# Start of a trunk layer on one core: the first channel products placed among the modulation products of one trunk layer

### Which function is being tuned?

```python
mod = silu(c) @ w_mod + b_mod            # prompt rows use c_ctx; w_mod is 1024 x 6144
sh1, sc1, g1, sh2, sc2, g2 = split(mod, 6)
u = rmsnorm(x, norm1_g) * (1 + sc1) + sh1
z = u @ w_in                             # w_in is 1024 x 5120
xr, xv, xg, ga, gb = split(z, 5)         # widths of 1024 each
y_a = rglru_branch(xr, ...)              # width-4 conv, gates, two scans
y_b = conformer_branch(xv, xg, ...)      # xv * sigmoid(xg), depthwise conv of 31 taps, layernorm, silu
merged = sigmoid(ga) * (y_a @ w_rnn_out) + sigmoid(gb) * (y_b @ w_conv_out)
x = x + g1 * (merged @ w_out)
v = rmsnorm(x, norm2_g) * (1 + sc2) + sh2
x = x + g2 * ec_moe(v, ...)              # 16 experts, then a final rmsnorm
```

### What does the change do?

- TensorE: the transposes of the tokens now stand among the chunks of the first modulation third. The six channel products of the first pass leave the loop: products 0 and 1, second modulation third, products 2 and 3, last third, products 4 and 5, with the turns of the thirds after products 2 and 4. The loop makes gates of pass i and channel products of pass i+1, three times, and the last gates follow it.
- Tokens are copied out of PSUM unscaled into `uT`, and scaled and shifted in place once the first third has given its columns. Scaling and splitting go by pairs of the eight channel tiles, and the first product waits for each pair, not for all.
- Loads: the first two blocks of `w_in` are asked for ahead of the second third, the third block ahead of the last third.
- The PSUM banks of the thirds and of their turns are others; the reciprocal of the norm on VectorE no longer waits for the vectors' transposes. The order of the small work on ScalarE and VectorE follows.
- One more hunk, left out of the diff below, creates the semaphores `xt_sample` and `xt_prompt`.

```diff
--- before.py
+++ after.py
@@ -64,7 +64,8 @@
 GATE_BANKS = (4, 0, 6, 2)
 MOE_SLOTS = [0, 1, 2, 3, 4, 5]
 MOD_BUFS = 7
-MOD_BANKS = (4, 5, 4)
+MOD_BANKS = (4, 6, 2)
+MOD_TURN_BANKS = (7, 7, 3)
 
 
 class Steps:
@@ -456,10 +459,13 @@
 
             for t in range(NT):
                 eng.dma_start(xr[:, t, :], x_prompt if t == 0 else x_sample[t - 1]).then_inc(x_loaded, 16)
-            for n in range(2 * KD):
+            for n in range(KD):
                 load_mod(n)
-            for kind in range(3):
-                load_a(0, kind)
+            load_a(0, 0)
+            load_a(0, 1)
+            for n in range(KD, 2 * KD):
+                load_mod(n)
+            load_a(0, 2)
             for n in range(2 * KD, 3 * KD):
                 load_mod(n)
             eng.dma_start(wr[:, :, :], w_router).then_inc(wr_loaded, 16)
@@ -645,30 +651,25 @@
             eng.wait_ge(r_ready, 1)
             for t in range(NT):
                 eng.activation(xn1[:, t, :], xr[:, t, :], ACT.Copy, scale=rstat[:, 3, t:t + 1]).then_inc(xn1_ready, 1)
+            for k in range(KD):
+                eng.wait_ge(xt_turned, k + 1)
+                eng.activation(uT[:, k, 0:NP], ps[:, 2 * (k % 2) + 1, 0:NP], ACT.Copy).then_inc(xt_prompt, 1)
             copy_mod(0)
-
-            def ut_part(k):
-
-                eng.wait_ge(xt_turned, k + 1)
-                eng.activation(uT[:, k, 0:NP], ps[:, 2 * (k % 2) + 1, 0:NP], ACT.Identity,
-                               scale=a1[:, k, 0:1], bias=modc[:, k, 0:1]).then_inc(ut_prompt, 1)
-
-            eng.wait_ge(a12_ready, 1)
-            for k in range(KD):
-                ut_part(k)
-            eng.wait_ge(ut_sample, KD)
-            eng.wait_ge(ut_prompt, KD)
-            for h in range(2):
-                eng.activation(u_hi[:, 4 * h:4 * h + 4, :], uT[:, 4 * h:4 * h + 4, :], ACT.Copy).then_inc(u_hi_ready, 1)
-
-            eng.wait_ge(cols_ready, 1)
-            lam = cols[:, C_TAB + 8 * G_LAM:C_TAB + 8 * G_LAM + 16]
-            step.did(eng.activation(sp[:, 0, :], lam, ACT.Abs))
-            step.wait()
-            eng.activation(sp[:, 1, :], sp[:, 0, :], ACT.Exp, scale=-1.0).then_inc(exp_lam_ready, 1)
-            copy_mod(1)
-            step.restart()
-            eng.wait_ge(consts_ready, 4)
+            eng.wait_ge(xt_prompt, KD)
+            eng.wait_ge(xt_sample, KD)
+
+            def u_prompt(j):
+
+                for k in (2 * j, 2 * j + 1):
+                    eng.activation(uT[:, k, 0:NP], uT[:, k, 0:NP], ACT.Identity, scale=a1[:, k, 0:1], bias=modc[:, k, 0:1])\
+                        .then_inc(ut_prompt, 1)
+
+            def u_high(j):
+
+                eng.wait_ge(ut_sample, 2 * j + 2)
+                eng.wait_ge(ut_prompt, 2 * j + 2)
+                eng.activation(u_hi[:, 2 * j:2 * j + 2, :], uT[:, 2 * j:2 * j + 2, :], ACT.Copy).then_inc(u_hi_ready, 1)
+
             def a_high(i, kind, first=False):
 
                 eng.wait_ge(wa_loaded[kind], i * 16 + 16)
@@ -760,10 +761,29 @@
                 step.restart()
 
             a_high(0, 0, first=True)
+            eng.wait_ge(a12_ready, 1)
+            u_prompt(0)
+            u_prompt(1)
+            u_high(0)
+            u_prompt(2)
+            u_high(1)
+            u_prompt(3)
+            u_high(2)
+            u_high(3)
             a_high(0, 1, first=True)
+
+            eng.wait_ge(cols_ready, 1)
+            lam = cols[:, C_TAB + 8 * G_LAM:C_TAB + 8 * G_LAM + 16]
+            step.did(eng.activation(sp[:, 0, :], lam, ACT.Abs))
+            step.wait()
+            eng.activation(sp[:, 1, :], sp[:, 0, :], ACT.Exp, scale=-1.0).then_inc(exp_lam_ready, 1)
+            step.restart()
+            a_high(0, 2, first=True)
+            eng.wait_ge(consts_ready, 4)
+            copy_xr(0)
+            copy_mod(1)
             copy_mod(2)
-            a_high(0, 2, first=True)
-            copy_xr(0)
+            eng.wait_ge(mod_used, 3 * KD)
             first_tap(0)
             with eng.Fori(0, 3) as i:
                 act_channels(i, False)
@@ -943,7 +963,7 @@
             def mod_columns(i):
 
                 eng.wait_ge(mod_turned, i + 1)
-                src = ps[:, 7, :].rearrange("p (q j r) -> p j q r", q=4, j=4)
+                src = ps[:, MOD_TURN_BANKS[i], :].rearrange("p (q j r) -> p j q r", q=4, j=4)
                 bias = cols[:, 16 * i:16 * i + 16].rearrange("p (j q) -> p j q", j=4)
                 for s in range(2):
                     ins = eng.tensor_tensor(modc[:, 16 * i:16 * i + 16, s].rearrange("p (j q) -> p j q", j=4), src[:, :, :, s], bias,
@@ -960,21 +980,45 @@
                 eng.wait_ge(a12_ready, 1 if v == 1 else 2)
 
             inverse_root(ssq_ready, NT, ms_ready, root_ready, 0, NT)
+            eng.wait_ge(root_ready, 1)
+            eng.reciprocal(rstat[:, 3, :], rstat[:, 2, :]).then_inc(r_ready, 1)
+            for k in range(KD):
+                eng.wait_ge(xt_turned, k + 1)
+                eng.tensor_copy(uT[:, k, NP:N], ps[:, 2 * (k % 2), :]).then_inc(xt_sample, 1)
             eng.wait_ge(cols_turned, 1)
             eng.tensor_copy(cols[:, 0:C_TAB + 8 * G_NLAM], ps[:, 6, 0:C_TAB + 8 * G_NLAM]).then_inc(cols_ready, 1)
-            eng.wait_ge(root_ready, 1)
-            eng.reciprocal(rstat[:, 3, :], rstat[:, 2, :]).then_inc(r_ready, 1)
+            eng.wait_ge(cols_ready, 1)
             mod_columns(0)
             modulated(a1, 1, C_N1)
-            for k in range(KD):
-                eng.wait_ge(xt_turned, k + 1)
-                eng.tensor_scalar(uT[:, k, NP:N], ps[:, 2 * (k % 2), :], a1[:, k, 1:2], modc[:, k, 1:2], ALU.mult, ALU.add)\
-                    .then_inc(ut_sample, 1)
-            for h in range(2):
-                eng.wait_ge(u_hi_ready, h + 1)
-                eng.tensor_tensor(u_lo[:, 4 * h:4 * h + 4, :], uT[:, 4 * h:4 * h + 4, :], u_hi[:, 4 * h:4 * h + 4, :].bitcast(F32),
+            eng.wait_ge(xt_sample, KD)
+
+            def u_sample(j):
+
+                for k in (2 * j, 2 * j + 1):
+                    eng.tensor_scalar(uT[:, k, NP:N], uT[:, k, NP:N], a1[:, k, 1:2], modc[:, k, 1:2], ALU.mult, ALU.add)\
+                        .then_inc(ut_sample, 1)
+
+            def u_low(j):
+
+                eng.wait_ge(u_hi_ready, j + 1)
+                eng.tensor_tensor(u_lo[:, 2 * j:2 * j + 2, :], uT[:, 2 * j:2 * j + 2, :], u_hi[:, 2 * j:2 * j + 2, :].bitcast(F32),
                                   ALU.subtract).then_inc(u_split, 1)
 
+            def a_low(i, kind):
+                eng.wait_ge(a_hi_ready, i * 3 + (kind + 1))
+                eng.tensor_tensor(a_lo[:, kind, :, :], wa(kind), a_hi[kind % 2][:, :, :].bitcast(F32), ALU.subtract)\
+                    .then_inc(a_split, 1)
+
+            u_sample(0)
+            a_low(0, 0)
+            u_low(0)
+            u_sample(1)
+            u_sample(2)
+            u_low(1)
+            u_sample(3)
+            u_low(2)
+            u_low(3)
+            a_low(0, 1)
 
             lam = cols[:, C_TAB + 8 * G_LAM:C_TAB + 8 * G_LAM + 16]
             nlam = cols[:, C_TAB + 8 * G_NLAM:C_TAB + 8 * G_NLAM + 16]
@@ -1002,16 +1046,10 @@
             step.wait()
             step.did(eng.tensor_scalar(lam, s, RG_C, None, ALU.mult))
             eng.tensor_scalar(nlam, s, -RG_C, None, ALU.mult).then_inc(decay_ready, 1)
+            a_low(0, 2)
             mod_columns(1)
             step.restart()
 
-            def a_low(i, kind):
-                eng.wait_ge(a_hi_ready, i * 3 + (kind + 1))
-                eng.tensor_tensor(a_lo[:, kind, :, :], wa(kind), a_hi[kind % 2][:, :, :].bitcast(F32), ALU.subtract)\
-                    .then_inc(a_split, 1)
-
-            a_low(0, 0)
-            a_low(0, 1)
             mod_columns(2)
             modulated(a2, 4, C_N2)
             eng.wait_ge(decay_ready, 1)
@@ -1114,7 +1152,6 @@
                 eng.tensor_copy(last[:, 1, bass.ds(i * 2, 2)], lr_r[:, :, 1, 0]).then_inc(lru_done, 1)
                 step.restart()
             copy_taps(0)
-            a_low(0, 2)
             with eng.Fori(0, 3) as i:
                 dve_channels(i, False)
             dve_channels(3, True)
@@ -1384,8 +1421,6 @@
             def mod_products(n):
                 i, k = n // KD, n % KD
                 eng.wait_ge(mod_loaded[n % MOD_BUFS], 16 * (n // MOD_BUFS + 1))
-                if n == 2 * KD:
-                    eng.wait_ge(mod_row_ready, 1)
                 for j in range(4):
                     ins = eng.matmul(ps[32 * j:32 * j + 32, MOD_BANKS[i], :], silu_c[:, k, :], mod_w[n % MOD_BUFS][:, 512 * j:512 * j + 512],
                                      start=k == 0, stop=k == KD - 1, tile_position=(0, 32 * j))
@@ -1397,7 +1432,7 @@
                 if i:
                     eng.wait_ge(modc_ready, i)
                 for q in range(4):
-                    ins = eng.transpose(ps[:, 7, P * q:P * q + P], mod_sums[i][:, P * q:P * q + P], ident[:, :])
```

(97 more changed lines are left out.)

### What does the profiler show before the change?

One profiled execution on the slowest core, in us unless ns is written; L12 is line 12 of the kernel. 1 busy time (PEld: TensorE's weight loads), 2 busy tenths in 40 slices (PEclk: granted clock), 3 DMA queues, 4 the chain that ended last, 5 costly groups with the idle time before them and its releaser, 6 DMA issues.

```text
span 1800.6 us, 21011 instructions
## 1 busy us (share of the span) xinstructions
PE 1669.5 (93%) x7966; PEld 1176.8 (65%) x7966; DVE 1399.4 (78%) x1308; ACT 1101.8 (61%) x859; POOL 275.3 (15%) x119
## 2 busy tenths in 40 slices
PE   4698889999999938999999999999999999999994
PEld 0298779778888725666666666666666666666662
DVE  0429999974334567988989989989989989989985
ACT  3325544542522335777777777777777777777773
POOL 2003435510000000002011012022022022022020
PEclk8799999999999968999999999999999999999997
DMA  9821111121325286999999999999999999999983
GB/s 389 312 67 57 39 61 40 50 68 59 96 71 165 104 338 237 362 391 366 378 390 373 376 390 359 389 386 367 386 389 362 383 387 371 381 390 370 379 337 124
DMA packets 142558, 492.49 MB, mean 274 GB/s; under 512 B 11257, under 2 KB 23705, under 8 KB 139456
## 3 DMA queue, kind: packets, MB, share of 16 engines
q1 hardware_dynamic: 137280, 475.75, 70.2%
q0 software_dynamic: 3776, 11.09, 2.8%
q10 hardware_dynamic: 1472, 5.25, 0.8%
HBM read 478.91 MB, written 13.16 MB: 273 GB/s over the span
## 4 chain that ended last, share of the span: by engine, by line
PE 81%; DVE 11%; DMA 5%; issue 1%; ACT 1%; SPq 0%; POOL 0%; DVEq 0%; another core or an unknown queue 0%; ACTq 0%; POOLq 0%
PE ps L1649 59%; PE ps L1493 12%; DVE ring L1076 5%; DMA ring<-in_w_mod 3%; PE ps L1455 2%; PE ps L1555 2%; PE ps L1573 1%; DVE ring L1104 1%; PE ps L1633 1%; DVE a_lo L1010 1%; PE ps L1390 1%; PE ps L1470 1%; DVE ring L1051 1%; PE ps L1627 1%; PE ps L1542 0%
## 5 line engine op out<-in xcount | busy, mean ns | idle before, releaser
L1307 DVE TENSOR_TENSOR ring_lo<-ring,w_hi 128x2048 fp32r<-128x2048 f32 x384 | 872.2, 2289 | 109.6 <-ACT w_hi L880 109.6
L880 ACT ACTIVATE w_hi<-ring 128x2048 fp32r<-128x2048 f32 x384 | 734.9, 1919 | 260.5 <-PE ps L1649 260.4
L1649 PE MATMUL ps<-w_hi,xe_hi 128*80 128x512 f32 x1024 | 402.9, 393 | 3.6 <-DVE xe_lo L1313 3.6
L1649 PE MATMUL ps<-ring_lo,xe_hi 128*80 128x512 f32 x1024 | 402.6, 393 | 0.0
L1649 PE MATMUL ps<-w_hi,xe_lo 128*80 128x512 f32 x1024 | 400.7, 391 | 0.0
L1649 PEld LDWEIGHTS ps<-w_hi,xe_hi 128*80 128x80 f32 x1024 | 151.8, 148 | 87.9 <-issue 4.3
L1649 PEld LDWEIGHTS ps<-w_hi,xe_lo 128*80 128x80 f32 x1024 | 151.7, 148 | 84.2 <-issue 0.5
L618 POOL DMA_INDIRECT acc_dram<-ya,idx_s x16 | 75.3, 4709 | 849.3 <-remote 849.3
L1649 PEld LDWEIGHTS ps<-ring_lo,xe_hi 128*80 128x80 f32 x1024 | 151.7, 148 | 81.0 <-issue 0.5
L1649 PE MATMUL ps<-w_hi,h_hi 128*80 128x512 f32 x512 | 203.1, 397 | 0.0
L1649 PE MATMUL ps<-ring_lo,h_hi 128*80 128x512 f32 x512 | 201.2, 393 | 0.0
(11 more groups left out here) (234 smaller groups left out, 2048.6 us busy)
## 6 DMA issues: line engine op xcount, KB each, us to landing
ring<-in_w_e SPq DMA_DIRECT2D x192, 2048.0 KB, 10.1
ring<-in_w_mod SPq DMA_DIRECT2D x24, 1024.0 KB, 15.7
ring<-in_w_in SPq DMA_DIRECT2D x12, 1024.0 KB, 5.1
ring<-in_w_in SPq DMA_DIRECT2D x16, 512.0 KB, 3.6
xr<-in_x_sample SPq DMA_DIRECT2D x8, 512.0 KB, 5.8
ring<-in_w_rnn_out SPq DMA_DIRECT2D x8, 512.0 KB, 3.7
ring<-in_w_conv_out SPq DMA_DIRECT2D x8, 512.0 KB, 3.8
ring<-in_w_out SPq DMA_DIRECT2D x8, 512.0 KB, 4.1
```

Source lines behind the costliest of these rows:

```text
L880: eng.activation(w_hi[m % 2][:, 2 * half:2 * half + 2, :], chunk(m)[:, 2 * half:2 * half + 2, :], ACT.Copy).then_inc(unit_hi, 1)
L1307: eng.tensor_tensor(w_lo(m)[:, 2 * half:2 * half + 2, :], w, w_hi[m % 2][:, 2 * half:2 * half + 2, :].bitcast(F32), ALU.subtract)\
L1649: ins = eng.matmul(ps[0:CAP, bank + b, :], x[:, k0 + kk, :], w[:, kk, 512 * b:512 * b + 512], start=first and kk == 0 and n == 0, stop=las ...
```

### What were the times without the change?

| what | value |
|---|---|
| median of 3 runs | 1800.69 us (1800.22 to 1802.33) |
| time of the profiled execution | 1802.36 us |
| its span | 1800.6 us |
| mean granted TensorE clock | 0.966 |
| TensorE, VectorE, ScalarE busy | 1669.5, 1399.4, 1101.8 us |
| chain of waits, 0 to 330 us: VectorE convolution, line 1076 | 28.4% |
| the same: DMA of `w_mod` | 16.4% |
| the same: TensorE channel products, line 1455 | 13.6% |
| moved by DMA, 0 to 45 us and 45 to 90 us | 390 and 312 GB/s |
| TensorE busy and its granted clock, 45 to 90 us | 29.57 us, 0.75 |

### What happened to the run time?

Change in run time: -1.3%.

The changed kernel takes 1778.47 us (median of 4, 1777.92 to 1779.17) beside 1801.24 us for the kernel before (median of 4, 1800.22 to 1802.33). The ratio is 0.9874, with a 95% interval of 0.9859 to 0.9889: 22.8 us faster. The forecast was 1779.5 us, within 1771 to 1790 us.

The account below looks back on a forecast made before the run. Modulation-matrix loads bound the kernel up to the first channel product, then VectorE. Last product at 41 + 4 + 45 + 15 + 4 = 109 us against 131, 22 us gained, less 1 us for taps: 1779.5 us, range 1771 to 1790 us.

Parts of the forecast that it names:

- the 11.48 and 16.30 us: Before the first channel product: TensorE was said to wait for modulation-matrix loads this long, starting the first pass's matmuls at 86.11 us.
- 45 us of products: First pass: the channel products on TensorE, 45 us in all, were to be put under the modulation-matrix loads.
- first product at 41 us: Start of the first pass: last chunk of the first third at 33.6 us, then preparation, first channel product at 41 us.
- 4 us lost at their start: First products on TensorE: about 3 us lost while VectorE delivers pairs, about 1 us more at the lower clock.
- 15 us of chunks: Behind the first product's start: 16 modulation chunks at 0.93 us each on TensorE, 15 us.
- 4 us of turns and waits: Behind the first product's start: turns hold TensorE 3 us, waits for late-requested last chunks 1 us.
- last product done at 109 us: End of the first pass: 41 + 4 + 45 + 15 + 4 = 109 us, against 131 us; 22 us gained.
- The 1 us taken off for the taps: VectorE's taps now wait for the last third's columns and may give back 1 us, leaving 21 us.
- The step that failed: Last chunk of each third: buffers let it be asked for only when that third begins; 1 us of such waits.
- a quarter of the token split: Ahead of the first product: only a quarter of the token split was counted, with 5.6 us for all of it.
- the raw copies: Token copies out of PSUM: said to lie before 41 us or under products, and counted there.
- The rival: ScalarE's and VectorE's in-order queues delay the convolution past 136.9 us, giving some 1806 us; slower had a chance of 0.04.

### Why was the prediction right?

**The main cause.** The kernel got 22.8 us faster because four of the six channel products of the first pass, 31.3 us of TensorE's work, now run before the last chunk of the modulation matrix lands; before, all six (44.92 us) stood behind it. From the landing of that chunk to the end of the last product it was 49.3 us before and is 18.0 us now. The chunk itself lands 7.8 us later (89.54 us instead of 81.77 us), which leaves 23.5 us. With all else of the change kept and only the products placed behind the 24 chunks again, the kernel took 1802.09 us, ratio 0.9998 (0.9988 to 1.0007) to the kernel before. So earlier norm, raw tokens, pairs, other banks and the peeled loop bring nothing that can be seen without it. Raw tokens and pairs let the products start sooner, as told below; the others were not taken out one by one.

**What bound the kernel.** The forecast said that TensorE waited for loads up to 86 us and that VectorE carried the chain from the end of the first products on. Both hold, but the 11.48 and 16.30 us that it read as waits of TensorE are transfers on the chain of waits, under which TensorE also worked: from 50 to 86.2 us it stood idle 9.3 us for chunks, in eight gaps, and 4.8 us for ScalarE's copies of the thirds. And not all 45 us of products came under the loads, as it said, but products 0 to 3. The last of the six products ended at 107.53 us instead of 131.03 us, 23.5 us earlier, and the first convolution started at 113.43 us instead of 136.93 us, 23.5 us too. The last pass's first taps came at 288.22 us against 311.69 us, again 23.5 us. So the loop passed the gain on whole up to there. From there to the indices that GpSimd makes for the experts' tokens it is 359.9 us before and 359.6 us after, 360.0 us in a second execution of the changed kernel, and up to 361.4 us in the kernels made from it. Why that stretch varies stays open, so time differences of 1 or 2 us are not put down to the start here. The Trainium skill, "Perfetto Trace Analysis", § Optimization Strategy, advises to interleave regimes that are bound by different engines; the trace agrees, with TensorE busy for 42.30 us of the stretch from 45 to 90 us instead of 29.57 us, at a granted clock of 0.98 instead of 0.75.

**The sum.** Forecast: first product at 41 us, 45 us of products, 4 us lost at their start, 15 us of chunks, 4 us of turns and waits, last product done at 109 us. Measured: the start at 41.87 us; products of 16.79 (two), 7.23, 7.30, 8.78 and 7.32 us, in all 47.4 us where 49 were counted; chunks 7.0 us for the second third and 9.65 us for the last, of which 2.24 us were waiting, so 14.4 us net; turns with their columns 2 x 0.79 us. 41.87 + 47.42 + 14.4 + 2.24 + 1.58 = 107.5 us.

The total is closer than its terms, and that part is luck. At the start 2.3 us were lost where 4 were counted, and they are split otherwise: the pairs held TensorE up for about 0.4 us instead of 3 us, and the lower clock (0.50 from 41.8 to 46.2 us) cost about 1.9 us instead of 1 us (estimates from the spacing of the matmuls, 0.27 us at the lower clock and 0.15 us at the full one). The turns took 1.6 us instead of 3 us, the wait for the last chunk 2.2 us instead of 1 us, and product 4 lost 1.5 us for which there was no term. The 1 us taken off for the taps waiting on the last third's columns did not happen: from the last product to the convolution it was 5.90 us before and after. So at the convolution 23.5 us were gained where 21 were forecast; the end shows 22.8 us.

**The step that failed.** The forecast put a wait of 1 us on the last chunk of a third being asked for only when that third begins. The wait was 2.24 us, 1.5 us more went to product 4 behind it (8.78 us against 7.30 us), and the late request was not the cause. With two chunks of the last third moved ahead of product 3, the last chunk was asked for 6.6 us sooner and still landed at 90.24 us, against 89.54 us; the time was 1779.27 us. From 62 to 90 us the loads ran at 379 GB/s with no room left. What was lost was lost from 52 to 60 us: seven full buffers, 75 GB/s, and TensorE in a product that frees none. With four chunks of the second third placed between products 0 and 1 the loads went on there at 325 GB/s, the last chunk was asked for at 83.00 us, no sooner than before (82.05 us), and came in time; the wait and the slower product vanished, and the kernel took 1775.12 us against 1779.68 us for the changed kernel beside it.

**The pairs.** The forecast counted on a quarter of the token split being enough to begin. With the first product made to wait for all four pairs it started at 48.35 us, and the kernel took 1785.45 us; its last product ended 5.6 us after that of the changed kernel. So the start is on the path, and starting on the first pair is worth 5.6 us there.

**Raw tokens.** The forecast held that the raw copies lie ahead of the start or under products. With the tokens scaled while being copied out of PSUM, and six of their eight tiles therefore turned later, the first product started 5.0 us later, the last ended 2.0 us later, and the kernel took 1782.26 us, ratio 0.9891 (0.9874 to 0.9907) to before where the changed kernel had 0.9874 (0.9859 to 0.9889). How much of that is the slower reading and how much the later turning was not taken apart. VectorE's scaling takes 806 ns a tile out of PSUM and 542 ns out of SBUF; the raw copy of 692 ns a tile is made from 25.3 to 33.0 us, ahead of the first third's columns. The Trainium skill, "VectorE: DVE Perf Modes", § Why PSUM operands drop a tier, says that a faster mode of this operation needs both SBUF read ports, while PSUM offers VectorE one; the two durations agree in direction.

**The rival.** The forecast's strongest way to the other side was that the in-order queues of ScalarE and VectorE hold TensorE up until the convolution starts later than at 136.9 us; no working stood behind the 1806 us it gave for that. The convolution started at 113.43 us. Up to 110 us TensorE waited 0.7 us on ScalarE's copy of a third, 0.7 us on columns and 0.5 us on raw copies. Its one long wait on these engines is that of 6.9 us for the first `u_lo`, ahead of the first product. There the order in the queues does show, if little: ScalarE made the high part of the first weight block (1.91 us from 35.59 us, when that block had landed) before it scaled the prompt tokens, whose factors were ready at 35.64 us, and VectorE then stood idle 0.41 us for `u_hi`. Another order was not tried.

### What carries over to other kernels?

Where one engine waits on a stream of loads, look for independent work that stands behind the stream only by program order, and put it between the parts of the stream; bring its operands up in pieces, so that it can begin with the first. Place that work so that the consumers which free load buffers are not away for longer than the buffers last. Where a load comes late, read GB/s by stretch: a stretch of low traffic ahead of one of full traffic was the cause here, and the time of the last request was not. Try copying raw out of PSUM while the scale is not known yet, if the copying engine is idle then.

### What did the runs show of the hardware that was not expected?

- A wait of 2.24 us on TensorE, behind seven chunks, was followed by the lower clock level (1.2 GHz): the granted clock in the window of 90 to 96 us was 0.72 and product 4 took 8.78 us, where the one ahead of it took 7.30 us. Without the wait the same window had 1.00 and the product took 7.23 us. With all pairs waited for, and in a second execution of the changed kernel, waits of 2.31 and 2.63 us there were likewise followed by 8.72 and 8.78 us. But in the kernel with two chunks placed early and in that with the tokens scaled out of PSUM product 4 ran in 7.24 and 7.23 us behind waits of 2.25 and 2.38 us. So the length of this wait does not decide it; what does was not settled. The window of the changed kernel:

```profile
90.00:96.00 6.00, 6.00 (x34) 5.43 (x27) 0.00 (x0) 0.60 (x1) 1.07 (x2) 0.72 1.07 346
```

- A request made 6.6 us sooner in a saturated stretch (DMA share 1.00, 379 GB/s) did not bring the chunk sooner: it landed at 90.24 us, and in two executions of the changed kernel at 89.54 and 90.06 us.
